# Two trunk layers on one core: the first norm's scale rows moved ahead of the weights, the first weight unit and first norm in halves

### What is the reference?

```python
def rms_norm(x, g):
    xf = x.astype(jnp.float32)
    y = xf * lax.rsqrt(jnp.mean(xf * xf, axis=-1, keepdims=True) + EPS)
    return (y * g.astype(jnp.float32)).astype(x.dtype)
...
def reference(x, g_mix, w_in, ...):
    for l in range(DEPTH):                     # DEPTH = 2
        h = rms_norm(x, g_mix[l])              # x: (1, 256, 1024) float32
        x = x + hybrid_mixer(h, w_in[l], ...)  # starts with h @ w_in[l]
        h = rms_norm(x, g_ffn[l])
        i = l // 2
        if l % 2 == 0:
            x = x + swiglu(h, ffn_w1[i], ffn_w3[i], ffn_w2[i])
        else:
            x = x + moe_swiglu(h, w_router[i], moe_w1[i], moe_w3[i], moe_w2[i])
    return rms_norm(x, g_final)
```

### Which lines change?

The load of the first scale rows goes from GpSimd's queue to SyncE's, behind x and ahead of the weights. Unit 0 is loaded in two halves on a semaphore each; its high parts and remainders are made in halves too, the second ones between the second and third block of activations, on both engines. The first norm scales half tiles, as the later ones do. The dense layer's ring of slots counts on the mixer's semaphores (`m_raw`), so that six are saved and three are new.

```diff
@@ SyncE
             for t in range(TT):
                 sp.dma_start(xres[:, t, :], x[0, t * P:(t + 1) * P, :]).then_inc(x_loaded[t], 16)
+            sp.dma_start(gains, gain[0]).then_inc(gain0_loaded, 16)
+            sp.dma_start(raw[:, 0, 0:UN // 2], mix_w[0, 0, :, 0:UN // 2]).then_inc(u_raw, 16)
...
-                    sp.dma_start(raw[:, slot, :], mix_w[l, u]).then_inc(m_raw[slot], 16)
+                    cols = slice(UN // 2 if n == 0 else 0, UN)
+                    sp.dma_start(raw[:, slot, cols], mix_w[l, u, :, cols]).then_inc(m_raw[slot], 16)
...
-                    sp.dma_start(raw[:, slot, :], gu_rows(s, t)).then_inc(d_raw[slot], 16)
+                    sp.dma_start(raw[:, slot, :], gu_rows(s, t)).then_inc(m_raw[slot], 16)
@@ GpSimd
-            pool.dma_start(gains, gain[0]).then_inc(gain0_loaded, 16)
@@ ScalarE
             def act_hi_of(n):
                 for i, b in enumerate(blocks(n)):
+                    if n == 0 and i == 2:
+                        act.wait_ge(m_raw[0], 16)
+                        act.copy(w_hi[:, 0, UN // 2:UN], raw[:, 0, UN // 2:UN]).then_inc(m_hi, 1)
...
             square_sums(0)
-            split_unit(0, 0)
+            act.wait_ge(u_raw, 16)
+            act.copy(w_hi[:, 0, 0:UN // 2], raw[:, 0, 0:UN // 2]).then_inc(u_hi, 1)
             act_hi_of(0)
             split_unit(0, 1)
...
-                act.wait_ge(d_raw[slot], arrivals)
+                act.wait_ge(m_raw[slot], 16 * mixer_arrivals(slot) + arrivals)
@@ VectorE
             def act_lo_of(n):
                 for i, b in enumerate(blocks(n)):
+                    if n == 0 and i == 2:
+                        dve.wait_ge(m_hi, 1)
+                        dve.tensor_tensor(w_lo[:, 0, UN // 2:UN], raw[:, 0, UN // 2:UN], f32(w_hi[:, 0, UN // 2:UN]),
+                                          ALU.subtract).then_inc(m_lo, 1)
...
-            normalise_stream(0, n_hn)
-            split_unit(0)
+            for t in range(TT):
+                dve.wait_ge(n_sq, t + 1)
+                dve.tensor_scalar(sumsq[:, t:t + 1], sumsq[:, t:t + 1], EPS, None, ALU.add).then_inc(n_ms, 1)
+            for t in range(TT):
+                for half in range(2):
+                    normalise_half(0, t, half)
+            dve.wait_ge(u_hi, 1)
+            dve.tensor_tensor(w_lo[:, 0, 0:UN // 2], raw[:, 0, 0:UN // 2], f32(w_hi[:, 0, 0:UN // 2]),
+                              ALU.subtract).then_inc(u_lo, 1)
             act_lo_of(0)
             split_unit(1)
@@ TensorE
-                        pe.wait_ge(m_lo, u + 1)
+                        if u == 0:
+                            pe.wait_ge(u_lo, 1)
+                        else:
+                            pe.wait_ge(m_lo, u + 1)
...
+                            if u == 0 and kk == KW // 2 and c == 0:
+                                pe.wait_ge(m_lo, 1)
```

More of the change, by code:

```diff
@@ L276, in hybrid_trunk @@
         gain0_loaded = sem("gain0_loaded")
+        u_raw, u_hi, u_lo = sem("u_raw"), sem("u_hi"), sem("u_lo")
         o_tile = sem("o_tile")
@@ L294, in hybrid_trunk @@
         dchain, achain = sem("dchain"), sem("achain")
-        d_raw = [sem(f"d_raw{i}") for i in range(6)]
         d_hi = [sem(f"d_hi{t}") for t in range(3)]
@@ L330, in per_set, with mixer_arrivals, dense_arrivals @@
             return len(range(s, NF, 3))
+        def mixer_arrivals(slot):
+            return len(range(slot, NUNIT, MRING))
+        def dense_arrivals(slot):
+            return (NF + 1) // 2 if slot in (0, 1, 5) else NF // 2
         def before_units(l):
@@ L412, in dense_step @@
                         sp.wait_ge(d_lo[2], s - 2)
-                    sp.dma_start(raw[:, slot, :], w2_rows(s - 1)).then_inc(d_raw[slot], 16)
+                    sp.dma_start(raw[:, slot, :], w2_rows(s - 1)).then_inc(m_raw[slot], 16)
             dense_step(0, 0, True, False, True)
@@ L419, in _ @@
                 sp.wait_ge(d_lo[t], 1)
-                sp.dma_start(raw[:, t, :], gu_rows(2, t)).then_inc(d_raw[t], 16)
+                sp.dma_start(raw[:, t, :], gu_rows(2, t)).then_inc(m_raw[t], 16)
             sp.wait_ge(m_lo, last_use(NUNIT, MRING, 2))
-            sp.dma_start(raw[:, 2, :], w2_rows(1)).then_inc(d_raw[2], 16)
+            sp.dma_start(raw[:, 2, :], w2_rows(1)).then_inc(m_raw[2], 16)
             with sp.Fori(0, (NF - 3) // 2) as j:
@@ L637, in split_unit @@
             def split_unit(l, u):
-                act.wait_ge(m_raw[u % MRING], 16 * (u // MRING + 1))
+                act.wait_ge(m_raw[u % MRING], 16 * (u // MRING + 1 + (dense_arrivals(u % MRING) if l > 0 else 0)))
                 if u >= before_units(l) + SRING:
@@ L817, in _ @@
             dense_step(NF // 2, 0, True, True)
-            act.wait_ge(d_raw[5], 16 * ((NF + 1) // 2))
+            act.wait_ge(m_raw[5], 16 * (mixer_arrivals(5) + (NF + 1) // 2))
             act.wait_ge(d_used[0], NF)
@@ L990, in normalise_half @@
                 dve.wait_ge(n_rstd, TT * n + t + 1)
-                dve.wait_ge(gain_loaded, 16 * n)
+                dve.wait_ge(gain_loaded if n > 0 else gain0_loaded, 16 * max(n, 1))
                 cols = slice(half * UC, (half + 1) * UC)
```

### Where does the old version spend its time?

One profiled execution on the slowest core, in us unless ns is written; L12 is line 12 of the kernel. 1 busy time (PEld: TensorE's weight loads), 2 busy tenths in 40 slices (PEclk: granted clock), 3 DMA queues, 4 the chain that ended last, 5 costly groups with the idle time before them and its releaser, 6 DMA issues.

```text
span 1506.8 us, 22354 instructions
## 1 busy us (share of the span) xinstructions
PE 1479.1 (98%) x8690; PEld 1290.2 (86%) x8690; DVE 1109.7 (74%) x988; ACT 919.2 (61%) x864; POOL 68.5 (5%) x95
## 2 busy tenths in 40 slices
PE   6999999999999999999999999999999999999997
PEld 6889999899998889999788888888888888888885
DVE  5647465554446656466698898888988888888888
ACT  5655444444344654444577777777777777777775
POOL 4000000100001000000020000000000000000200
PEclk9999999999999999999999999999999999999998
DMA  8554443765426454341898998989989899898993
GB/s 329 186 174 145 159 159 129 315 219 188 176 82 252 169 168 165 144 169 45 344 379 341 395 418 328 418 346 395 408 336 419 343 397 399 344 419 344 382 420 124
DMA packets 60765, 417.02 MB, mean 277 GB/s; under 512 B 6992, under 2 KB 7120, under 8 KB 12448
## 3 DMA queue, kind: packets, MB, share of 16 engines
q1 hardware_dynamic: 55152, 397.43, 67.5%
q0 software_dynamic: 5552, 18.73, 3.2%
HBM read 405.09 MB, written 11.05 MB: 276 GB/s over the span
## 4 chain that ended last, share of the span: by engine, by line
PE 94%; DVE 2%; ACT 1%; issue 1%; DMA 1%; POOL 0%; DVEq 0%; ACTq 0%; POOLq 0%
PE ps L1581 30%; PE ps L1583 30%; PE ps L1582 30%; PE ps L1918 1%; PE ps L1687 1%; PE ps L1710 1%; DMA merged<-in_gain 1%; DVE w_lo L1037 0%; PE ps L1925 0%; PE ps L1696 0%; DMA raw<-in_moe_gu 0%; DVE hn L993 0%; DVE w_lo L1333 0%; ACT w_hi L839 0%; PE ps L1934 0%
## 5 line engine op out<-in xcount | busy, mean ns | idle before, releaser
L1333 DVE TENSOR_TENSOR w_lo<-raw,w_hi 128x2048 fp32r<-128x2048 f32 x261 | 597.9, 2291 | 79.6 <-ACT w_hi L839 73.1
L839 ACT CAST w_hi<-raw 128x2048 fp32r<-128x2048 f32 x260 | 498.1, 1916 | 168.8 <-PE ps L1583 166.4
L1581 PE MATMUL ps<-act_hi,w_hi 128*128 128x256 f32 x1120 | 318.8, 285 | 1.7 <-DVE act_lo L1028 1.7
L1582 PE MATMUL ps<-act_lo,w_hi 128*128 128x256 f32 x1120 | 316.8, 283 | 0.0
L1583 PE MATMUL ps<-act_hi,w_lo 128*128 128x256 f32 x1120 | 316.7, 283 | 0.0
L1581 PE MATMUL ps<-w_hi,xs_hi 128*128 128x512 f32 x708 | 284.3, 402 | 0.6 <-DVE w_lo L1333 0.6
L1037 DVE TENSOR_TENSOR w_lo<-raw,w_hi 128x2048 fp32r<-128x2048 f32 x80 | 182.4, 2289 | 136.6 <-ACT w_hi L645 136.6
L1583 PE MATMUL ps<-w_hi,xs_lo 128*128 128x512 f32 x708 | 276.8, 391 | 0.0
L1582 PE MATMUL ps<-w_lo,xs_hi 128*128 128x512 f32 x708 | 276.1, 390 | 0.0
L645 ACT CAST w_hi<-raw 128x2048 fp32r<-128x2048 f32 x80 | 152.3, 1908 | 145.3 <-PE ps L1583 142.4
L1581 PEld LDWEIGHTS ps<-act_hi,w_hi 128*128 128x128 f32 x1120 | 214.6, 192 | 4.9 <-issue 3.7
(11 more groups left out here) (321 smaller groups left out, 1681.0 us busy)
## 6 DMA issues: line engine op xcount, KB each, us to landing
raw<-in_moe_gu SPq DMA_DIRECT2D x174, 1024.0 KB, 9.9
raw<-in_moe_w SPq DMA_DIRECT2D x88, 1024.0 KB, 9.7
raw<-in_mix_w SPq DMA_DIRECT2D x80, 1024.0 KB, 4.9
raw<-in_dense_gu SPq DMA_DIRECT2D x22, 1024.0 KB, 4.8
raw<-in_dense_w SPq DMA_DIRECT2D x11, 1024.0 KB, 4.9
x_rows<-zeros POOLq DMA_DIRECT2D x8, 512.0 KB, 6.3
xtok<-x_rows POOLq DMA_DIRECT2D x7, 512.0 KB, 8.2
y_rows<-yrow POOLq DMA_DIRECT2D x7, 512.0 KB, 9.0
```

Of the source, the lines that this page charges most:

```text
L839: act.copy(w_hi[:, slot, :], src).then_inc(e_hi[t], 1)
L1333: dve.tensor_tensor(w_lo[:, slot, :], raw[:, 3 * t + fs, :] if src is None else src, f32(w_hi[:, slot, :]), ALU.subtract).then_inc(e_lo[t], 1)
L1581: pe.matmul(o, a_hi, b_hi, start=start, stop=False, skip_group_check=True)
L1582: pe.matmul(o, a_hi, b_lo, start=False, stop=False, skip_group_check=True)
```

### How long did it take before?

| what | value |
|---|---|
| median of 3 runs | 1509.09 us (1508.31 to 1509.15) |
| the profiled execution, its own time | 1508.36 us |
| span of the profile | 1506.8 us |
| TensorE (PE) busy | 1479.1 us, 98% of the span |
| VectorE (DVE) busy | 1109.7 us, 74% |
| ScalarE (ACT) busy | 919.2 us, 61% |
| mean granted TensorE clock | 0.997 |
| PE busy in 0 to 8, 8 to 15, 15 to 23.5 us | 0.00, 3.52, 8.49 us |
| DMA in the same stretches | 276, 422, 420 GB/s |

### What was expected?

Bound up to 15 us by a chain (scale rows, normalisation, weight split, rest of activations), then by TensorE. 2.2 us from earlier normalisation plus net 0.7 us from halves make 2.9 us: 1506.2 us, range 1505.3 to 1507.6.

### Did it help?

Change in run time: -0.15%.

The changed kernel takes 1506.24 us (median of 20 runs, 1505.63 to 1508.44) against 1508.84 us before: 2.60 us less by the medians; the ratio of the means is 0.9985 with an interval of 0.9979 to 0.9991. The span of the profiled execution falls from 1506.8 to 1504.2 us, by the same 2.6 us. The runs of the changed kernel fall in two groups, 14 at 1505.63 to 1506.78 us and 6 at 1507.45 to 1508.44 us; the profiled execution (1505.72 us) is of the first.

A forecast was written before the change was run, and what follows sets the result against it.

The forecast's parts named there:

- a gain at the first matmul reaches the end: TensorE is the bound after the first matmul, so what that matmul gains should reach the end nearly whole.
- the scale rows land at about 7.1 us: Load of the scale rows, behind x and ahead of the weights: landing at about 7.1 us.
- the norm then waits for the second sum of squares alone: Start of normalisation: statistics come last, done at 7.34 us, so it starts near 7.4 instead of 9.58 us.
- The two DMA rates: Loads of x and gain, 1.57 MB: DMA moved 276 GB/s over the first 8 us, 422 GB/s afterwards.
- The half operations: Four half normalisations take 2.8 us where two whole took 2.4; half the weight subtraction, 1.1 us, leaves the chain.
- The step that failed: Chain from norm through weight split to first matmul: forecast to start at about 12.1 instead of 15.0 us.
- The split of the sum: Gain at the first matmul: 2.2 us from normalisation starting earlier, net 0.7 us more from the halves, 2.9 us together.
- The feared loss: TensorE starved in units 1 and 2: the 2.9 us eaten, half a microsecond more lost, 1509.6 us; slower: chance 0.03.
- GpSimd's constants: Constants made on GpSimd, part of the feared starving of TensorE: finished at the same time as before.
- the joint semaphores: Semaphores shared by the dense layer and mixer: they change only what ScalarE waits on, worth nothing.

### Why the prediction of 1506.2 us held, and which of its steps failed

The main cause: the first matmul starts 2.66 us earlier (15.01 to 12.35 us), and since TensorE is the bound from there on, the span shortens by 2.6 us. It starts earlier because two chains were shortened at once: the scale rows land at 7.1 instead of 9.4 us, and the first weight unit is split in halves. Alone, the two move the first matmul by 0.34 and 1.27 us.

- That a gain at the first matmul reaches the end held: TensorE's waits behind the first transposes sum to about 7 us before and after.
- That the scale rows land at about 7.1 us, and that the norm then waits for the second sum of squares alone, held. It starts at 7.23 us (forecast 7.4). The two DMA rates that the forecast gave, 276 GB/s over the first 8 us and 422 GB/s at their end, put the 1.57 MB of x and scale rows at 6.5 us and not 7.1; nothing hangs on it, as the sum of squares comes later (7.17 us).
- The half operations were sized rightly: four half normalisations in 2.74 us (forecast 2.8), half a subtraction in 1.23 us (forecast 1.1).
- The step that failed: the forecast let VectorE pass straight from the norm to the weights, as though the first half unit were already there. It was not. The half landed near 9.3 us, ScalarE needed 1.05 us for its high part, and VectorE stood idle for 0.41 us. This wait and the 0.1 us of the longer subtraction outweighed the 0.2 us by which the norm ended early (9.97 us, forecast 10.2), and the first matmul came at 12.35 us and not 12.1: 2.66 us gained for 2.9 forecast.
- The split of the sum failed too. The forecast booked 2.2 us to the scale rows and 0.7 us to the halves. With the scale rows moved alone the first matmul moved by only 0.34 us, because the whole first unit, ready for VectorE at 11.6 us, then came last. With weight unit and norm in halves and the scale rows left where they were it moved by 1.27 us, because the scale rows came last (8.9 us). The two shorten parallel chains, so most of each part's worth is there only with the other.
- Not foreseen: the pace of TensorE's first matmuls. With the scale rows moved alone, TensorE stood idle for 2.25 us between its transposes and its first matmul, ran the next 28 matmuls 0.213 us apart instead of 0.12 in the traced execution (1510.98 us), and the kernel took 1509.76 us by the median, 1.05 us more than before. With TensorE kept busy by throw-away products it took 1508.21 us. In the changed kernel 6 of 20 runs lie some 2 us above the rest; with TensorE kept busy none of 11 does, and the median is 1506.02 us. That those six runs have matmuls at half pace fits this, but no trace of such a run of the changed kernel was taken. They lift its median by 0.3 us, from 1505.93 us for the other 14, and so by chance to the forecast of 1506.2 us.
- That the median was met to 0.1 us is luck in another way too: the forecast took its 2.9 us off 1509.09 us, the median of three runs of the kernel before, and twenty runs of it have 1508.84.
- The feared loss, TensorE starved in the second unit, stayed out: its remainder is done at 17.7 us (15.42 and 2.29), and TensorE, at 48 matmuls of 0.12 us from 12.35 us, needs it at 18.1 us. GpSimd's constants also came earlier than before, not at the same time: the last of them (`zrow`) starts at 16.07 instead of 17.20 us.
- That the joint semaphores are worth nothing was not run alone. In the profiled executions 2.6 us of the 2.66 us at the first matmul reach the end of the span, which leaves room for some 0.1 us at most.

### What carries over to other kernels?

Where two loads feed one engine ahead of the first matmul, read when each arrives at that engine: shortening one helps only until the other comes last, so moving the scale rows alone bought 0.34 us of the 2.3 us by which they came earlier. Look at the distance between the starts of the first matmuls as well as at the start of the first: work that wakes TensorE early and then leaves it waiting can lose more in its pace than the earlier start brings. Attribute a gain to the parts of a change by putting each back, not by the terms of a sum.

### What did the hardware show that was not expected?

The Trainium skill (TensorE: Matmul & The Clock Gate, Part 1: The HAM clock gate) says that the array is at half rate by default, that activity releases it, and that one kernel can count 6, 11 or 14 slow matmuls from one run to the next. The traces agree with the two levels: 28 slow matmuls with the scale rows moved alone, 6 with the norm whole, none in the profiled execution of the changed kernel. That the count varies from run to run of one kernel no trace here shows; the groups of run times fit it.

With the first unit loaded in half rows (4 KB of every 8 KB) the DMA moved 232 GB/s for 1.5 us (7.0 to 8.5 us), where with whole rows it moved 431 GB/s, so that the first half lands only 0.5 us ahead of the whole. The next stretch, in which the second half is loaded in half rows too, has 437 GB/s; so half rows alone do not explain the dip, and its cause stays open.
